# The output projection's sample rows on four column groups, and the router's passes in another order

## The chip, the cores and the metric

The kernel runs on one core of a Trainium2 chip. The metric is the device time of one execution in microseconds (us). A profile is of one execution, which has a time of its own.

## The reference, cut to what matters

One step of a decoder layer for a prompt of 1024 tokens and 8 samples of 4 new tokens (32 rows) with the same weights, all in float32. Model width 1024.

```python
def merge(...):                      # the three attentions' outputs, joined
    o = concatenate([o_fox, o_nsa, o_hg], -1)          # (tokens, 1024)
    return einsum('btc,cd->btd', o, w_out)             # output projection
x = layer_norm(ALPHA * x + merge(...), ln1_g, ln1_b)   # eps 1e-5
def route(x, router_w, router_bias):  # 16 experts in 4 groups, top 2
    s = sigmoid(x @ router_w)
    sb = s + router_bias
    gscore = sum(top_k(sb.reshape(n, 4, 4), 2)[0], -1)
    gsel = argmax(gscore, -1)
    _, idx = top_k(where(in group gsel, sb, NEG), 2)
    w = s * sum(one_hot(idx, 16), -2)
    return w / sum(w)
def moe_block(x, ...):                # each token through its two experts
    comb = route(x, router_w, router_bias)
    hh = silu(x @ w1[e]) * (x @ w3[e]) * comb
    return hh @ w2[e]
x = layer_norm(ALPHA * x + moe_block(x, ...), ln2_g, ln2_b)
```

The outputs are the new x of prompt and samples and the updated caches.

## The kernel before, in words

The program is written by hand for each engine: an instruction list for TensorE, ScalarE, VectorE, GpSimd (POOL) and the sync engine (SP), held together by semaphores. `e.wait_ge(*E.at(name))` waits for a named event, `.then_inc(*E.done(name))` raises it. Engines run their lists in order, so an instruction that waits holds all that stand behind it.

PSUM has eight banks in two rings of four: `vec`, which VectorE empties, and `act`, which ScalarE empties. `E.free(ring)` waits until the bank's last content was drained, `E.bank(ring)` takes the next bank, `E.filled` and `E.drained` say so to the other side; both sides pass through a ring in the same order of jobs.

The stages are: input projections and the HGRN2 scan, the attentions of the prompt, the output stage (`p5`), and the mixture of experts (`moe`). The change is in the output stage. Tokens lie in nine tiles: 0 to 7 are 128 prompt rows each, tile 8 the 32 sample rows. `X[:, t, :]` holds a tile's residual and then x1, the normalised result.

In the output stage TensorE goes through the tiles (line 1168 on): `project_out(t, half)` (line 1001) adds up 8 chunks of 128 channels into one bank of 512 output columns; the tile's token columns are the weights that are loaded, `Wo` is what moves. Between the products stands the attention of the samples, whose steps wait for VectorE and ScalarE, and which delivers tile 8's input during tile 5. `turn_x1(t)` (line 1135) transposes x1 of a tile, half into a `vec` bank and half into an `act` bank; both engines copy it to `x1T` (`transposed`, lines 1323 and 1649). `route_logits(g)` (line 1146) multiplies the router's weights, 16 columns padded to 32, with x1T of one group of tiles (`ROUTED`: 0 to 3, 4 to 5, 6 to 8) on four column groups of the array: chunk c writes PSUM partitions 32 (c mod 4) onward. ScalarE copies the four parts out (`logit_parts`, line 1540), `sum_logits` (line 1160) adds them by a product, ScalarE takes the exponential (`router_exp`, line 1546), and VectorE chooses the two experts of each token (`route`, line 2141).

VectorE adds the residual to each product (`add_residual`, line 2105) and normalises a tile (`normalise_tile`, line 2113): statistics of both halves, their aggregate, the variance plus eps, a first pass (x - mean) * gain, a wait for 1/deviation, and a second pass that ends in x1. 1/deviation comes from ScalarE as exp(-0.5 ln(v)) (`rstd_of`, line 1505). In ScalarE's list that stands behind the copies that are due in the same tile, at `t == 2` behind the eight copies of the samples' turned keys (line 1522).

GpSimd stores each tile of x1 to DRAM (line 2459). When the choices of all tiles are made, TensorE counts the tokens ahead of each (line 1210), VectorE works out places (from line 2213), GpSimd gathers rows for the first expert tiles, and the expert loop starts. SP loads the first expert's weights when the last output product is done (line 616) and the others when the experts are known (line 623).

Of the kernel before, what the change touches and what calls it, by code (L numbers as in the profile page):

```python
# [13 lines left out]
P = 128  # L14
# [36 lines left out]
ROUTED = (range(0, 4), range(4, 6), range(6, 9))  # L51
FIRST = 17
# [168 lines left out]
def program(nc, ctx, I, O_, known):  # L221
# [35 lines left out]
    eps_col, eps_out = z.take(1), z.take(1)  # L257
# [412 lines left out]
    def _(e):  # L670
# [330 lines left out]
        def project_out(t, half):  # L1001
            r = rows(t)
            if t == 0:
                e.wait_ge(*E.at(f"wo{half}_in"))
            e.wait_ge(*E.free("vec"))
            bk = E.bank("vec")
            for c in range(NC):
                src = oTh[:, c - 4, t * P:t * P + r] if c >= 4 else QT[:, c, t * P:t * P + r] if t < 8 else oTs[:, c, :]
                last = mm(bk[:r], src, Wo[half][:, c, :], start=c == 0, stop=c == NC - 1)  # L1009
            last.then_inc(*E.filled("vec", "projected out"))  # L1010

# [147 lines left out]

        def sum_logits(g):  # L1160
# [7 lines left out]
        for t in range(NT):  # L1168
            if t == 8:
                e.wait_ge(*E.at("sample attention done"))  # L1170
            project_out(t, 0)
            if t == 6:
                route_logits(0)
            if t == 7:
                route_logits(1)
            if t == 5:
                turn_sample_sums()
            if t == 8:
                turn_x1(7)
            project_out(t, 1)  # L1180
# [14 lines left out]
            if t == 6:  # L1195
                sum_logits(0)
                for x in ROUTED[1]:
                    turn_x1(x)
            if t == 7:
                sum_logits(1)  # L1200
                turn_x1(6)
        turn_x1(8)
        route_logits(2)
# [98 lines left out]
    def _(e):  # L1302
# [255 lines left out]
        for t in range(NT):  # L1558
# [13 lines left out]
            if t == 7:  # L1572
                logit_parts(1)
                router_exp(1)
                transposed(x1T, ("x1T by act", 2), [6])
            if t == 8:
                transposed(x1T, ("x1T by act", 2), [7])
            rstd_of("ln1", t)
        transposed(x1T, ("x1T by act", 2), [8])
# [64 lines left out]
    def _(e):  # L1644
# [460 lines left out]
        def add_residual(t, half):  # L2105
# [5 lines left out]
            stt(x, x, ALPHA, bk[:r], ALU.mult, ALU.add).then_inc(*E.drained("vec"))  # L2111

        def normalise_tile(tag, t, name, eps):
            x, r = X[:rows(t), t, :], rows(t)
            e.wait_ge(*E.own())
            for half in range(2):
                e.bn_stats(stats[:r, t, 6 * half:6 * half + 6], x[:, 512 * half:512 * half + 512]).then_inc(*E.done())
# [7 lines left out]
            e.wait_ge(*E.at(("rstd", tag, t)))  # L2125
# [49 lines left out]
        for t in range(NT):  # L2175
# [4 lines left out]
            if t == 7:  # L2180
                e.wait_ge(*E.at("router_in"))
# [360 lines left out]
```

## Time and profile before

| | |
|---|---|
| time, median of 3 runs | 1352.04 us (1351.51 to 1355.97) |
| the profiled execution | 1354.18 us |
| its span | 1352.3 us |
| PE busy, share of the span | 1230.2 us, 91% |
| DVE | 757.9 us, 56% |
| ACT | 411.6 us, 30% |
| POOL | 169.1 us, 13% |
| output products (L1009), 288 records | 128.2 us |

PE is TensorE, PEld its weight loads, DVE VectorE, ACT ScalarE. A float32 product leaves two records for each pass. The span is what the trace covers of the execution; the time is taken around it. Busy shares are means over stages with different limits, so what a change in one stage is worth is read in that stage: in the chain of waits, which follows the work that ended last back through whatever released it, and in the timelines of the engines.

### The profile page before, as it was taken

To read this page: it belongs to the slowest core of one execution; us is meant where nothing else is said; L and a number is where in the kernel's file an instruction comes from. 1 tells how busy PE (TensorE), PEld (TensorE's weight loads), DVE (VectorE), ACT (ScalarE), POOL (GpSimd) and SP (SyncE) were. 2 spreads that over 40 slices of the span, in tenths; PEclk is the share of its full clock that TensorE was granted. 3 is DMA by queue.
4 is the path that set the end of the run, shared out by engine and by line. 5 is a ranking of instruction groups with operands and counts; after the bars stand their busy time and mean duration, and the time that the engine had idled before them with its cause. 6 is when DMAs were issued, how large, how long until landed. Compare 5 with 4: busy or idle time off the path is not lost.

```text
span 1352.3 us, 19490 instructions
## 1 busy us (share of the span) xinstructions
PE 1230.2 (91%) x6850; PEld 743.8 (55%) x6850; DVE 757.9 (56%) x1772; ACT 411.6 (30%) x872; POOL 169.1 (13%) x177
## 2 busy tenths in 40 slices
PE   6999999999999999889898999999839999999880
PEld 4687777877876545656566664445324333333320
DVE  6844765755654102577778773434764433334766
ACT  4331422322322101346576771313201111111331
POOL 0121031220211000110000000000001111112323
PEclk8999999999999999989999999999958999999995
DMA  9840120130201303124110006400267977576974
GB/s 296 268 117 1 33 63 2 32 63 19 78 1 48 108 6 63 69 58 127 43 42 1 17 17 196 135 32 16 85 223 256 322 269 257 209 266 228 325 287 148
DMA packets 126245, 163.19 MB, mean 121 GB/s; under 512 B 31617, under 2 KB 100529, under 8 KB 126166
## 3 DMA queue, kind: packets, MB, share of 16 engines
q1 hardware_dynamic: 111014, 108.56, 26.3%
q0 software_dynamic: 15152, 53.60, 10.9%
q8 instruction: 47, 0.77, 0.2%
q14 instruction: 32, 0.26, 0.1%
HBM read 225.02 MB, written 36.45 MB: 193 GB/s over the span
## 4 chain that ended last, share of the span: by engine, by line
PE 74%; DVE 14%; DMA 5%; issue 3%; ACT 2%; POOL 1%; DVEq 0%; POOLq 0%; ACTq 0%
PE act L701 16%; PE vec L1256 10%; PE vec L1009 9%; PE vec L730 7%; PE vec L759 4%; PE act L934 4%; PE vec L922 3%; PE vec L1269 2%; PE act L1269 2%; DMA arena<-x_rows,arena 2%; PE act L946 2%; DMA out_y_prompt<-arena 2%; PE act L959 1%; DVE arena L1963 1%; PE vec L711 1%
## 5 line engine op out<-in xcount | busy, mean ns | idle before, releaser
L701 PE MATMUL act<-arena 128*128 128x352 f32 x768 | 238.6, 466 | 0.0
L701 PEld LDWEIGHTS act<-arena 128*128 128x128 f32 x768 | 145.2, 193 | 76.0 <-issue 3.1
L1256 PE MATMUL vec<-arena 128*64 128x512 f32 x768 | 174.3, 606 | 4.1 <-DMA arena<-in_exp_w 3.0
L1009 PE MATMUL vec<-arena 128*128 128x512 f32 (+1 forms) x288 | 128.2, 600 | 0.8 <-DVE arena L1988 0.8
L1256 PEld LDWEIGHTS vec<-arena 128*64 128x64 f32 x768 | 54.5, 139 | 107.1 <-issue 106.8
L730 PE MATMUL vec<-arena 128*128 128x512 f32 (+1 forms) x256 | 100.3, 546 | 0.0
L1009 PEld LDWEIGHTS vec<-arena 128*128 128x128 f32 (+1 forms) x288 | 51.5, 182 | 69.2 <-issue 67.3
L1502 ACT ACTIVATE arena<-arena 128x640 f32<-128x640 f32 (+15 forms) x128 | 81.3, 639 | 9.0 <-DVE arena L1963 8.9
L1963 DVE CUSTOM_DVE_ANT_0 arena<-vec,arena 128x128 f32<-128x128 f32 (+6 forms) x168 | 68.8, 430 | 24.6 <-PE vec L922 15.6
L2295 DVE TENSOR_SCALAR arena<-arena 128x256 f32<-128x256 f32 x24 | 7.1, 296 | 132.6 <-ACT arena L1593 132.5
L1493 ACT COPY arena<-act 128x512 f32<-128x512 f32 (+11 forms) x176 | 63.1, 428 | 54.4 <-PE act L934 54.1
L934 PE MATMUL act<-arena 128*128 128x128 f32 (+4 forms) x440 | 65.8, 286 | 13.8 <-DVE arena L1979 13.0
L922 PE MATMUL vec<-arena 64*128 64x512 f32 (+11 forms) x376 | 69.8, 454 | 2.9 <-ACT arena L1463 2.3
L730 PEld LDWEIGHTS vec<-arena 128*128 128x128 f32 x256 | 47.6, 190 | 44.3 <-issue 27.7
L1777 DVE COPY_PREDICATED arena<-arena,vec 128x512 f32<-128x512 int32 x64 | 44.6, 731 | 48.3 <-PE vec L759 46.5
L759 PEld LDWEIGHTS vec<-arena 128*128 128x128 f32 x512 | 61.9, 192 | 9.9 <-DVE arena L1760 3.8
L934 PEld LDWEIGHTS act<-arena 128*128 128x128 f32 (+4 forms) x440 | 46.9, 141 | 34.0 <-DVE arena L1979 20.9
L759 PE MATMUL vec<-arena 128*128 128x128 f32 x512 | 62.7, 276 | 3.0 <-DVE arena L1760 3.0
L711 PE MATMUL vec<-arena 128*128 128x128 f32 (+1 forms) x576 | 65.3, 275 | 0.0
L711 PEld LDWEIGHTS vec<-arena 128*128 128x128 f32 (+1 forms) x576 | 64.5, 183 | 1.3
L1755 DVE TENSOR_TENSOR arena<-arena 128x512 f32<-128x512 f32 (+1 forms) x28 | 28.4, 1015 | 55.6 <-PE vec L759 55.6
L1352 ACT ACTIVATE arena<-act,arena 128x352 f32<-128x352 f32 x36 | 19.9, 553 | 122.6 <-PE act L701 122.6
(427 smaller groups left out, 1887.0 us busy)
## 6 DMA issues: line engine op xcount, KB each, us to landing
arena<-in_exp_w SPq DMA_DIRECT2D x144, 1024.0 KB
y_rows<-arena POOLq DMA_DIRECT2D x24, 512.0 KB, 6.6
arena<-in_w_in SPq DMA_DIRECT2D x16, 512.0 KB, 6.7
arena<-in_x_prompt SPq DMA_DIRECT2D x8, 512.0 KB, 5.9
x_spill<-arena POOLq DMA_DIRECT2D x8, 512.0 KB, 4.0
arena<-x_spill SPq DMA_DIRECT2D x8, 512.0 KB, 5.2
arena<-in_cache_fox_kv SPq DMA_DIRECT2D x16, 256.0 KB, 3.3
x_rows<-arena POOLq DMA_DIRECT2D x8, 512.0 KB, 2.9
```

Source lines behind the costliest of these rows:

```text
L701: last = mm(bk[:, 0:n], W[k % 2][:, c, m * P:(m + 1) * P], xT[:, c, a:a + n], start=c == 0, stop=c == NC - 1)
L711: last = mm(bk[:r, o:o + P], xT[:, c, t * P:t * P + r], W[h % 2][:, c, 3 * P:4 * P], start=c == 0, stop=c == NC - 1)
L730: last = mm(bk[:r, 0:width], xT[:, c, t * P:t * P + r], w[:, c, 0:width], start=c == 0, stop=c == NC - 1)
L759: last = mm(bk[:, c * P:(c + 1) * P], a[:, ch], b[:, ch], start=True, stop=True)
L922: mm(bk[:, 0:n], q[s, h, i * P:(i + 1) * P], k[:, 0:n], start=True, stop=True).then_inc(*E.filled("vec", *events))
L934: last = e.transpose(bk[:n, c * P:(c + 1) * P], score_tiles(d)[j][:, (a + c) * P:(a + c) * P + n], ident)
L1009: last = mm(bk[:r], src, Wo[half][:, c, :], start=c == 0, stop=c == NC - 1)
L1256: last = mm(gu_bank[p][o], xgT[p][:, c, o], Wgu[:, slot, c, :], start=c == 0, stop=c == NC - 1)
L1269: last = mm(dn_bank[half][o], hT[p][:, f, o], Wd[:, slot, f, half * 512:(half + 1) * 512], start=f == 0, stop=f == 1)
L1493: e.copy(turned_tiles(d)[j][:w, a:a + k, :], bk[:w, 0:k * P].rearrange("p (c n) -> p c n", c=k)).then_inc(*E.drained("turned", ("pt", d, j)))
L1502: act(s, s, ACT.Exp, scale=-1.0, bias=sm_[:, least(i, kind, j):least(i, kind, j) + 1], accum_out=sm_[:, j:j + 1]).then_inc(*E.done(("exps" ...
L1963: ins = e.tensor_tensor_reduce(out=out, in0=in0, in1=bias, scale=1.0, scalar=prior, op0=ALU.add, op1=ALU.min, accum_out=sm_[:, col + m[j]: ...
```

## The change

The sample rows are projected by `project_samples`: in one bank, four column groups of 32 token columns, each against 256 of the 1024 output columns, between products of tile 6 and tile 7. VectorE adds the residual of each group from its own 32 partitions (`add_sample_residual`). All engines that follow the order of tiles take them in the order `SERVED`, tile 8 ahead of tile 7. The router passes of groups 0 and 1 run inside the products of tile 6, after four of the eight chunks, and their sums and turnings move with them; ScalarE and VectorE follow in their lists. The pass of group 2 is cut in two: tiles 6 and 8 ahead of the turning of tile 7, and tile 7 behind it, in the same bank. Statistics of a half tile are taken right behind that half's residual. For tile 7 the deviation comes from one Sqrt on ScalarE and a reciprocal on VectorE, and two one-column activations load the tables of Sqrt, ahead of it, and of Exp, behind it; they write two new columns that stand in front of the other buffers.

```diff
@@ -49,6 +49,7 @@
 GELU = 2 * HALF_GELU
 WINDOWS = NTOK // 16 + 16 * DB - 1
 ROUTED = (range(0, 4), range(4, 6), range(6, 9))
+SERVED = (0, 1, 2, 3, 4, 5, 6, 8, 7)
 FIRST = 17
 SK = PAST + NS
 SKC = SK + NCMPS
@@ -254,7 +255,7 @@
     C = {n: consts[:, a:a + w] for n, (a, w) in CONST.items()}
     ident, ones = C["ident"], C["ones"]
     ln_g, ln_b = z.take(D), z.take(D)
-    eps_col, eps_out = z.take(1), z.take(1)
+    eps_col, eps_out, spare = z.take(1), z.take(1), z.take(2)
     stats, mv, rstd = z.take(NT * 12, NT), z.take(NT * 2, NT), z.take(NT)
     LF, GT, tmp9 = z.take(NT * 4, NT), z.take(NT * 12, NT), z.take(NT * 16, NT)
     QTs = z.take(H * NS, H)
@@ -998,16 +999,28 @@
         e.wait_ge(*E.at("kv_out"))
         e.wait_ge(*E.at(("hgrn done", H - 1)))
 
-        def project_out(t, half):
+        def project_out(t, half, between=None):
             r = rows(t)
             if t == 0:
                 e.wait_ge(*E.at(f"wo{half}_in"))
             e.wait_ge(*E.free("vec"))
             bk = E.bank("vec")
             for c in range(NC):
-                src = oTh[:, c - 4, t * P:t * P + r] if c >= 4 else QT[:, c, t * P:t * P + r] if t < 8 else oTs[:, c, :]
+                src = oTh[:, c - 4, t * P:t * P + r] if c >= 4 else QT[:, c, t * P:t * P + r]
                 last = mm(bk[:r], src, Wo[half][:, c, :], start=c == 0, stop=c == NC - 1)
+                if c == 3 and between:
+                    between()
             last.then_inc(*E.filled("vec", "projected out"))
+
+        def project_samples():
+            e.wait_ge(*E.at("sample attention done"))
+            e.wait_ge(*E.free("vec"))
+            bk = E.bank("vec")
+            for c in range(NC):
+                src = oTh[:, c - 4, SEQ:NTOK] if c >= 4 else oTs[:, c, :]
+                for g in range(4):
+                    last = mm(bk[32 * g:32 * g + 32, 0:256], src, Wo[g // 2][:, c, g % 2 * 256:g % 2 * 256 + 256], start=c == 0, stop=c == NC - 1)
+            last.then_inc(*E.filled("vec"))
 
         def turn_sample_keys():
             e.wait_ge(*E.free("vec"))
@@ -1157,6 +1170,16 @@
                 last = mm(bk[o, 0:n], rw[:, c, :], x1T[:, c, a:a + n], start=c < 4, stop=c >= 4)
             last.then_inc(*E.filled("act"))
 
+        def late_logits(tiles, bk):
+            for t in tiles:
+                e.wait_ge(*E.at(("x1T by act", t)))
+                e.wait_ge(*E.at(("x1T by vec", t)))
+                a, n = (t - ROUTED[2][0]) * P, rows(t)
+                for c in range(NC):
+                    o = slice(32 * (c % 4), 32 * (c % 4) + 32)
+                    last = mm(bk[o, a:a + n], rw[:, c, :], x1T[:, c, t * P:t * P + n], start=c < 4, stop=c >= 4)
+            return last
+
         def sum_logits(g):
             e.wait_ge(*E.at(("logit parts", g)))
             e.wait_ge(*E.free("act"))
@@ -1165,19 +1188,15 @@
                 last = mm(bk[:rows(t), n * NE:(n + 1) * NE], parts[:, n * P:n * P + rows(t)], C["logit_sum"], start=True, stop=True)
             last.then_inc(*E.filled("act"))
 
-        for t in range(NT):
-            if t == 8:
-                e.wait_ge(*E.at("sample attention done"))
-            project_out(t, 0)
-            if t == 6:
-                route_logits(0)
-            if t == 7:
-                route_logits(1)
+        for t in range(7):
+            project_out(t, 0, (lambda: route_logits(0)) if t == 6 else None)
             if t == 5:
                 turn_sample_sums()
-            if t == 8:
-                turn_x1(7)
-            project_out(t, 1)
+            if t == 6:
+                sum_logits(0)
+                for x in ROUTED[1]:
+                    turn_x1(x)
+            project_out(t, 1, (lambda: route_logits(1)) if t == 6 else None)
             if t == 0:
                 turn_sample_keys()
             if t == 1:
@@ -1193,14 +1212,18 @@
                 for x in ROUTED[0]:
                     turn_x1(x)
             if t == 6:
-                sum_logits(0)
-                for x in ROUTED[1]:
-                    turn_x1(x)
-            if t == 7:
                 sum_logits(1)
-                turn_x1(6)
+        project_samples()
+        project_out(7, 0)
+        turn_x1(6)
+        project_out(7, 1)
         turn_x1(8)
-        route_logits(2)
+        ahead = E.jobs["act"] + 2
+        e.wait_ge(*E.at(("drained", "act", ahead - len(banks["act"]))))
+        late_logits((6, 8), banks["act"][ahead % len(banks["act"])])
+        turn_x1(7)
+        e.wait_ge(*E.free("act"))
+        late_logits((7,), E.bank("act")).then_inc(*E.filled("act"))
         sum_logits(2)
 
         e.wait_ge(*E.at("choices"))
@@ -1555,7 +1578,11 @@
                 last = act(rs[:NS, 8, :], bk[:NS, full * NE:n * NE], ACT.Exp, scale=-1.0)
             last.then_inc(*E.drained("act", ("router exp", g)))
 
-        for t in range(NT):
+        def deviation_of(t):
+            e.wait_ge(*E.at(("variance", "ln1", t)))
+            act(rstd[:rows(t), t:t + 1], rstd[:rows(t), t:t + 1], ACT.Sqrt).then_inc(*E.done(("deviation", "ln1", t)))
+
+        for t in SERVED[:-1]:
             if t == 1:
                 sparse_keys_turned()
             if t == 2:
@@ -1569,14 +1596,16 @@
                 logit_parts(0)
                 router_exp(0)
                 transposed(x1T, ("x1T by act", 1), ROUTED[1])
-            if t == 7:
                 logit_parts(1)
                 router_exp(1)
-                transposed(x1T, ("x1T by act", 2), [6])
+            rstd_of("ln1", t)
             if t == 8:
-                transposed(x1T, ("x1T by act", 2), [7])
-            rstd_of("ln1", t)
-        transposed(x1T, ("x1T by act", 2), [8])
+                transposed(x1T, ("x1T by act", 6), [6])
+                act(spare[:, 0:1], eps_col, ACT.Sqrt).then_inc(*E.done())
+        deviation_of(7)
+        act(spare[:, 1:2], eps_col, ACT.Exp).then_inc(*E.done())
+        transposed(x1T, ("x1T by act", 8), [8])
+        transposed(x1T, ("x1T by act", 7), [7])
         logit_parts(2)
         router_exp(2)
 
@@ -2109,12 +2138,22 @@
             e.wait_ge(*E.full("vec"))
             bk = E.job("vec")
             stt(x, x, ALPHA, bk[:r], ALU.mult, ALU.add).then_inc(*E.drained("vec"))
+            e.wait_ge(*E.own())
+            e.bn_stats(stats[:r, t, 6 * half:6 * half + 6], x).then_inc(*E.done())
+
+        def add_sample_residual():
+            e.wait_ge(*E.at("xres8_in"))
+            e.wait_ge(*E.full("vec"))
+            bk = E.job("vec")
+            for g in range(4):
+                x = X[:NS, 8, 256 * g:256 * g + 256]
+                stt(x, x, ALPHA, bk[32 * g:32 * g + 32, 0:256], ALU.mult, ALU.add).then_inc(*(E.done() if g < 3 else E.drained("vec")))
+            e.wait_ge(*E.own())
+            for half in range(2):
+                e.bn_stats(stats[:NS, 8, 6 * half:6 * half + 6], X[:NS, 8, 512 * half:512 * half + 512]).then_inc(*E.done())
 
         def normalise_tile(tag, t, name, eps):
             x, r = X[:rows(t), t, :], rows(t)
-            e.wait_ge(*E.own())
-            for half in range(2):
-                e.bn_stats(stats[:r, t, 6 * half:6 * half + 6], x[:, 512 * half:512 * half + 512]).then_inc(*E.done())
             e.wait_ge(*E.own())
             e.bn_aggr(mv[:r, t, :], stats[:r, t, :]).then_inc(*E.done())
             e.wait_ge(*E.own())
@@ -2122,7 +2161,13 @@
             e.wait_ge(*E.at(f"{tag}_in"))
             stt(x, x, mv[:r, t, 0:1], ln_g[:r], ALU.subtract, ALU.mult).then_inc(*E.done())
             e.wait_ge(*E.own())
-            e.wait_ge(*E.at(("rstd", tag, t)))
+            if t == 7:
+                transposed(x1T, ("x1T by vec", 8), [8])
+                e.wait_ge(*E.at(("deviation", tag, t)))
+                e.reciprocal(rstd[:, 7:8], rstd[:, 7:8]).then_inc(*E.done())
+                e.wait_ge(*E.own())
+            else:
+                e.wait_ge(*E.at(("rstd", tag, t)))
             stt(x, x, rstd[:r, t:t + 1], ln_b[:r], ALU.mult, ALU.add).then_inc(*E.done((name, t)))
 
         def step(ins, *ev_):
@@ -2172,30 +2217,28 @@
                 step(tt(csum[:, t + 1, :], csum[:, t, :], rm[:, t, :], ALU.add), *(["choices"] if t == 8 else []))
 
         sample_operands()
-        for t in range(NT):
+        for t in SERVED:
             if t == 3:
                 e.memset(rs, 0.0).then_inc(*E.done())
                 e.memset(rw[:, :, NE:], 0.0).then_inc(*E.done("router zeros"))
                 e.memset(csum[:, 0, :], 0.0).then_inc(*E.done())
-            if t == 7:
-                e.wait_ge(*E.at("router_in"))
-                route(ROUTED[0])
             if t == 8:
-                route(ROUTED[1])
-            add_residual(t, 0)
-            if t == 5:
-                sample_outputs()
-            if t == 8:
-                transposed(x1T, ("x1T by vec", 2), [7])
-            add_residual(t, 1)
+                add_sample_residual()
+            else:
+                add_residual(t, 0)
+                if t == 5:
+                    sample_outputs()
+                if t == 6:
+                    transposed(x1T, ("x1T by vec", 1), ROUTED[1])
+                    e.wait_ge(*E.at("router_in"))
+                    route(ROUTED[0])
+                if t == 7:
+                    transposed(x1T, ("x1T by vec", 6), [6])
+                add_residual(t, 1)
             if t == 2:
                 sample_scores()
             if t == 5:
                 transposed(x1T, ("x1T by vec", 0), ROUTED[0])
-            if t == 6:
-                transposed(x1T, ("x1T by vec", 1), ROUTED[1])
-            if t == 7:
-                transposed(x1T, ("x1T by vec", 2), [6])
             normalise_tile("ln1", t, "x1", EPS)
             if t == 0:
                 sample_keys()
@@ -2205,8 +2248,10 @@
                 sample_probs()
             if t == 4:
                 sample_sums()
+            if t == 6:
+                route(ROUTED[1])
         E.ev.at["x1 normalised"] = (E.key, E.ev.count[E.key])
-        transposed(x1T, ("x1T by vec", 2), [8])
+        transposed(x1T, ("x1T by vec", 7), [7])
         route(ROUTED[2])
         b3 = [P, NT, NE]
 
@@ -2456,7 +2501,7 @@
 
 
         E.stage("moe")
-        for t in range(NT):
+        for t in SERVED:
             e.wait_ge(*E.at(("x1", t)))
             e.dma_start(x1_rows[t * P:t * P + rows(t)], X[:rows(t), t, :]).then_inc(*E.moved("x1_stored", "x1 stored"))
 
```

## Rows read from the trace of the kernel before

**Rows 1.** The page's chain that ended last: shares of the span by engine.
```profile
PE 74%; DVE 14%; DMA 5%; issue 3%; ACT 2%; POOL 1%; DVEq 0%; POOLq 0%; ACTq 0%
```

**Rows 2.** The chain in order of time, output stage: start us, us, engine, line.
```profile
923.47 0.44 PE act L1143 x4
923.91 6.88 PE vec L1009 x16
930.79 1.86 PE act L1157 x16
932.65 7.08 PE vec L1009 x16
...
949.20 1.00 PE act L1157 x16
...
966.57 7.01 PE vec L1009 x16
...
973.68 0.69 DVE arena L2111
...
974.38 1.28 DVE arena L2117 x2
...
976.32 1.28 ACT L1510
...
985.26 0.20 DVE arena L2147
```

**Rows 3.** TensorE's timeline: start us, us, line, out<-in, form, count [idle before <-releaser].
```profile
848.80 2.12 PE L1033 MATMUL act<-arena 128*128 128x128 f32 x16 [0.77 <-ACT arena L1522]
...
864.61 1.94 PE L1065 MATMUL vec<-arena 128*32 128x256 f32 x32
...
980.67 2.15 PE L1157 MATMUL act<-arena 128*32 128x288 f32 x16 [0.36 <-ACT arena L1328]
983.34 1.26 PE L1165 MATMUL act<-arena 128*128 128x16 f32 x6 [0.52 <-ACT arena L1544]
...
1015.46 1.11 PE L1236 MATMUL act<-arena 128*128 128x128 f32 x4 [0.84 <-DMA arena<-x_rows,arena]
1016.37 1.06 PE L1236 MATMUL vec<-arena 128*128 128x128 f32 x4
```

**Rows 4.** VectorE's timeline, output stage.
```profile
921.13 1.32 DVE L1654 COPY arena<-vec 128x512 f32<-128x512 f32 x2
...
947.43 0.19 DVE L2147 TENSOR_SCALAR arena<-arena 128x64 f32<-128x64 f32 x1
...
955.07 0.69 DVE L2111 SCALAR_TENSOR_TENSOR arena<-arena,vec 128x512 f32<-128x512 f32 x1
...
960.20 0.21 DVE L2119 BATCH_NORM_AGGREGATE arena<-arena 128x2 f32<-128x12 f32 x1
...
963.66 0.17 DVE L2147 TENSOR_SCALAR arena<-arena 128x32 f32<-128x32 f32 x1
...
970.09 0.67 DVE L2111 SCALAR_TENSOR_TENSOR arena<-arena,vec 32x512 f32<-32x512 f32 x1
...
977.93 1.27 DVE L2126 SCALAR_TENSOR_TENSOR arena<-arena 32x1024 f32<-32x1024 f32 x1 [0.67 <-ACT arena L1510]
979.92 0.29 DVE L1654 COPY arena<-vec 128x128 f32<-128x128 f32 x1 [0.72 <-PE vec L1143]
```

**Rows 5.** Windows: us, busy PE, PEld, DVE, ACT, POOL, clock, DMA, GB/s.
```profile
974.00:979.00 5.00, 0.00 (x0) 0.00 (x0) 4.23 (x7) 1.69 (x3) 0.00 (x0) 0.71 0.81 261
979.00:980.50 1.50, 1.05 (x8) 0.92 (x8) 0.49 (x2) 0.15 (x1) 0.50 (x1) 0.50 1.09 348
```

**Rows 6.** ScalarE's timeline: one copy of a turned half tile.
```profile
966.61 0.59 ACT L1328 COPY arena<-act 128x512 f32<-128x512 f32 x1 [4.26 <-PE act L1143]
```

**Rows 7.** VectorE's groups by form, 813 to 1008 us: the reciprocal of one column.
```profile
L2072 DVE RECIPROCAL arena<-arena 128x1 f32<-128x1 f32 x4 | 0.7, 164 | 0.1
```

**Rows 8.** Line 1065 alone: its records' ns, least, median, most.
```profile
L1065 PE MATMUL vec<-arena x32: 377/380/404, 864.6 to 866.2; 128*32 128x256 f32 x32
```

## The prediction, made from the trace of the kernel before

> **What bounds the kernel now.** I read the chain of waits first. By its shares the end is set mostly by TensorE, then VectorE [rows 1], so a change pays where TensorE's queue gets shorter, or where VectorE holds it up. In order of time the chain through the output stage shows where: up to 973.58 us it is TensorE's own work, product after product, and after the last one, which ends at 966.57 + 7.01 = 973.58, it turns into a ladder: residual, statistics, root, normalisation, turning, router, choices [rows 2]. Each product of 8 passes over 512 columns takes 6.88 to 7.08 us, and the two of tile 8, which has 32 rows and not 128, take just as long (7.01). So two products of a quarter of the rows cost 14.02 us of a queue that is full. The timeline of TensorE gives the price of the other form and of the ladder's TensorE steps [rows 3], that of VectorE what it has to do beside the products [rows 4], and the windows the clock [rows 5]. Last I read single rows of ScalarE and of two lines [rows 6 to 8].
>
> **TensorE's queue up to the last product.** Four times, a pass of 128 x 32 weights over 256 columns, in turn on four column groups, is what line 1065 does: 32 records (two for each pass) in 1.94 us [rows 3]. project_samples issues 8 chunks x 4 groups = 32 passes, 64 records: 2 x 1.94 = 3.9 us. The bounds: four groups wholly side by side at the product's rate, 7.01 / 2 = 3.5 us; nothing side by side, the 14.02 us of before. I take 3.9, as the row has the same weights, width and rotation. The router passes of tiles 0 to 3 (1.86 us) and 4 to 5 (1.00 us) move, but stay in the queue. Today the product behind a router pass takes 7.08 instead of 6.88 [rows 2]; the second half of an interrupted product pays that 0.2 us in the same number of places. Turning tile 7 (two banks at 0.44, 0.9 us) leaves the queue ahead of the last product. So the last product, now (7, 1), ends at 973.58 - 14.02 - 0.9 + 3.9 = 962.55.
>
> No wait that is moved up stops TensorE, by this time. Product (6, 0) starts at 923.91 and has done four chunks at 927.3; the copies of tiles 0 to 3 that the pass inside it needs are out by 924.6, one 0.59 us copy [rows 6] behind the last turning at 923.91. Product (6, 1) ends one product earlier than today's second router pass (949.20 + 1.00), plus 0.2: 943.5. What VectorE and ScalarE owe its inner pass (tiles 4 and 5 turned) is out by 936. The sample rows wait for an attention result that is there since tile 5.
>
> **VectorE now comes late by 0.6 us.** Its list behind product (6, 0) is residual, half the statistics, two copies and the router's choice for tiles 0 to 3, 955.07 - 947.43 = 7.64 us [rows 4]. That runs from 935.75 to 943.4, so the residual of (6, 1) starts with its product at 943.6. From there the rows of tile 6 add up: residual to statistics 0.72, one half of the statistics 0.67 (the other half is done ahead), aggregate to the end of the normalisation 963.66 - 960.20 = 3.46, that is 948.5; the choice for tiles 4 and 5, 970.09 - 963.66 = 6.43, to 955.0. Now the sample rows: four residuals of 32 x 256 in place of two of 32 x 512. No row has that form. The nearest is 32 x 512 from PSUM, 0.67 [rows 4]: half of it each from below, all of it from above, 1.3 to 2.7 us for four; I take 1.5, as VectorE takes 0.17 us for 32 columns and 0.67 for 512 [rows 4], so 0.4 for 256, and neighbours overlap a little. Then both statistics 1.31 and 3.46: 961.26. Tile 7: residual 0.72, half the statistics 0.67, copy of tile 6 0.62 (two take 1.32), so the last residual starts at 963.27, though its product was there at 962.65. That 0.6 us is lost behind VectorE.
>
> A rule of the Trainium skill (TensorEngine Tiling (Array Packing), PSUM Bottleneck) speaks to just this: packing the array makes TensorE faster, but not the emptying of PSUM, which may become the bottleneck. Going by TensorE alone the gain would be 0.6 us more; no run yet shows which holds.
>
> **The last tile's ladder.** Today, from residual to the end of the normalisation: 973.68 [rows 2] to 977.93 + 1.27 = 979.20, 5.52 us, with 0.67 us of VectorE idle behind the first normalising pass [rows 4], because ScalarE takes a log, loads a table for 1.28 us, and takes an exponential [rows 2]. After: residual 0.72, half the statistics 0.67, aggregate, variance and first pass 1.6 as today (974.38 + 1.28 to 977.93 - 0.67), so 966.26; copy of tile 8 0.29 [rows 4], reciprocal 0.16 [rows 7], second pass 1.28: x1 of tile 7 at 967.98, 4.71 us. The square root (0.2 us, its table loaded ahead at about 960.5, when ScalarE has nothing else) is done long before the first pass is over. The waits that are added hold little: behind VectorE's wait for the root stand only the reciprocal and the pass. Behind ScalarE's reload of the exponential's table (965.2 to 966.7) stands the copy of tile 8, 0.27, so that its logits run until 967.6, before x1 of tile 7. If that cover goes, it costs what the load is late. Gain up to here: 979.20 - 967.98 = 11.22 us.
>
> **From x1 to the router's choice.** Today 985.26 - 979.20 = 6.06 us for 32 columns of turning and 288 of logits. After, 128 columns of turning and 128 of logits, on a TensorE that has had almost nothing to do since 963.9. Its clock today: full (2.4 GHz) up to the last product, 0.71 granted from 974 to 979 and 0.50 (1.2 GHz) behind [rows 5], so it fell about 2.1 us into those 5, some 2.5 us after the last product. The pause ahead of turning tile 7 is 964 to 968, so I take 1.2 GHz. At that level one bank of four turnings takes 1.11 and two overlap to 2.0 [rows 3]; the copy 0.59; the logits 2.15 x 128 / 288 = 1.0 (between that and the whole 2.15); from the end of the logits to the choice 985.26 - 982.82 = 2.44 as today; with three hand-overs 6.18 us. That is 0.12 us dearer than today: 0.3 us more in the copy and 0.9 more in the turning stand against 1.15 less in the logits. Gain 11.1 us.
>
> **A stall that goes, early on.** TensorE idles 0.77 us at 848.03 until ScalarE's copies drain [rows 3]; these stand behind the root of tile 1, which stands behind its statistics. Half of the statistics now run beside the product, 0.65 us earlier, so 0.65 of the 0.77 go. What is late next there is TensorE's own writing of the fourth bank.
>
> **Costed at nothing:** the stores of x1 in the new order on POOL's queue (the 512 KB of tile 7 come last, where 128 KB did, some 28 us before the first gather waits for them); SP's first expert load, which waits for the last product and moves up with it; and the eight bytes by which the two spare columns move all buffers behind them. What follows the choices hangs on them and moves up as a whole.
>
> **The sum.** 11.1 + 0.65 = 11.75 us. The profiled execution took 1354.18 us (span 1352.3 and 1.9 around it); it would take 1342.4. It lies 2.1 above the median of the runs, 1352.04, which I forecast from: 1340.3.
>
> **The rivals.**
> - The clock does not fall in the shorter pause, as late logits stand in it. Turning 0.95 instead of 2.0, logits 0.5 less, the last sums half of 1.26 [rows 3]: 2.05 us more, 1338.2. For it: a pause of 4 and not 5.7 us. Against: today it fell after 2.5. Chance 0.12.
> - The column groups do not run side by side. 32 passes of 256 columns at the product's rate are the 14.0 us of before; the last product ends at 972.7, x1 at 977.5, and 1.7 - 0.12 + 0.65 = 2.2 us remain: 1349.8, no change that counts. Against it: line 1065. Chance 0.05.
> - Slower: each record of the sample product waits for the end of the one before it. A record of line 1065 lasts 380 ns [rows 8]; 64 are 24.3 us. The last product ends at 983.0, x1 comes at 987.8, 8.6 late, less 0.65 and plus 0.12: 1360.1. It decides from 16.3 us for project_samples (3.9 + 0.6 + 11.75), 0.25 us a record. For it: these passes add to a bank that four groups share; against it, line 1065 does too, at 0.06 a record. Chance 0.03.
> - The change does not do what it says at tile 1: ScalarE paces TensorE at that bank anyway and the 0.65 us stay: 1341.0. Chance 0.03.
> - A table switch keeps ScalarE for longer than its load. Then the copy of tile 8 comes later, its logits end at 968.5 and tile 7's turning waits 0.5: 1340.8. Against it: the load of 976.32 ends at 977.60 [rows 2], and the pass that waits for the exponential behind it starts at 977.93 [rows 4]. Chance 0.03. The Trainium skill (ScalarE: Activation LUTs, What ACT_TABLE_LOAD costs) counts about 1.28 us of load and 1.38 us of drain for every switch; the trace agrees with the load and shows no such drain.
>
> **How the numbers follow.** The forecast has 0.74. Below it lie the full clock (2.05) and cheaper residuals (0.2), 1338, and a little for the spread of the runs. Above it residuals of 0.67 each (1.2), logits that do not shrink with their width (1.15) and the stall that stays (0.65): 3 us, 1343.3, and a little again. Range 1337 to 1344.5; it leaves out the cases in which the groups do not overlap. A measurement of this kernel tells about 0.3% (4 us) from no change. Faster by more: 0.74 + 0.12 + 0.03 + 0.03 = 0.92; within: 0.05; slower: 0.03.
>
> **What would show it.** In the changed kernel's trace: 64 records of the sample product in 3.7 to 4.1 us; no TensorE pause between 813 and its last full product, which ends near 962 (the stall at line 1033 is under 0.2); the residual of (7, 1) released by VectorE's own work, not by the product; 1.2 GHz at the turning of tile 7; the router's last choice starting near 973.5. Wrong would be: a pause inside products (6, 0) or (6, 1), a sample product of over 5 us, or a time after the choices that does not move with them.

## The result and the profile after

The changed kernel took 1347.31 us (median of 6 runs, 1344.02 to 1350.22); beside it the kernel before took 1355.49 (6 runs, 1351.51 to 1357.63). The ratio is 0.9947, with an interval of 0.9928 to 0.9967: faster, by 4.5 to 9.8 us. The forecast was 1340.3, with a range of 1337 to 1344.5, and a saving of 11.75. The time is missed by 7.0 us and the saving by 3.6.

The page's chain hardly changes its shares; compare [rows 1]. Its lines, and the first and last product of the output stage, say where to look:

```profile
PE 74%; DVE 15%; DMA 5%; issue 3%; ACT 3%; POOL 0%; DVEq 0%; POOLq 0%; ACTq 0%
```

TensorE's timeline of the kernel after (start us, us, line, out<-in, form, count, idle before and its releaser), from the first output product to the product that counts the choices (a line at the edge of the window asked for counts only what lies in it):

```profile
822.78 1.56 PE L1010 MATMUL vec<-arena 128*128 128x512 f32 x3 [0.75 <-DVE arena L2017]
...
878.24 14.03 PE L1010 MATMUL vec<-arena 128*128 128x512 f32 x32
...
950.39 3.66 PE L1022 MATMUL vec<-arena 128*32 128x256 f32 x64
953.98 7.15 PE L1010 MATMUL vec<-arena 128*128 128x512 f32 x16
...
961.84 7.05 PE L1010 MATMUL vec<-arena 128*128 128x512 f32 x16
...
974.99 1.12 PE L1156 MATMUL vec<-arena 128*128 128x128 f32 x4 [0.56 <-DVE arena L2171]
975.89 1.06 PE L1156 MATMUL act<-arena 128*128 128x128 f32 x4
977.68 1.08 PE L1180 MATMUL act<-arena 128*32 128x128 f32 x16 [0.73 <-ACT arena L1351]
979.27 1.25 PE L1188 MATMUL act<-arena 128*128 128x16 f32 x6 [0.51 <-ACT arena L1567]
988.41 0.85 PE L1233 MATMUL vec<-arena 128*128 128x144 f32 x2 [7.89 <-DVE arena L2217]
```

The first output product, the fourth pair and the counting product of the kernel before:

```profile
813.91 1.56 PE L1009 MATMUL vec<-arena 128*128 128x512 f32 x3 [0.75 <-DVE arena L1988]
...
869.95 15.72 PE L1009 MATMUL vec<-arena 128*128 128x512 f32 x32
...
992.73 0.85 PE L1210 MATMUL vec<-arena 128*128 128x144 f32 x2 [8.13 <-DVE arena L2172]
```

The first output product and the counting product cut each execution in three, and the cut decides the case:

| us | up to the first output product | output stage to the choices | from there to the end |
|---|---|---|---|
| before | 813.9 | 178.8 | 359.6 |
| after | 822.8 | 165.6 | 360.0 |

The output stage gained 13.2 us. The stretch ahead of it, where the change does no more than move the buffers by two columns, lost 8.9. Of the 13.2, 1.7 are not the change's either: the fourth pair of products, at about 870 us, took 15.72 us in this execution of before, with a granted clock of 0.57 from 870 to 874, and 14.03 at full clock in the one of after. The changed kernel too has executions with the slow pair (e1 and i1 below). I take it out of every stage below (177.1 for before; "corrected").

The windows show what happened ahead of the stage. Columns are the window, its length, busy time (and records) of PE, PEld, DVE, ACT and POOL, the granted clock, the DMA share and GB/s. First the kernel before, then after:

```profile
590.00:600.00 10.00, 9.93 (x57) 5.40 (x55) 7.81 (x39) 6.17 (x23) 0.00 (x0) 0.81 0.06 3
600.00:610.00 10.00, 7.89 (x66) 5.73 (x63) 8.82 (x31) 5.65 (x17) 1.56 (x1) 1.00 0.08 7
```

```profile
590.00:600.00 10.00, 10.00 (x39) 5.01 (x39) 5.55 (x31) 4.90 (x19) 0.00 (x0) 0.50 0.06 3
600.00:610.00 10.00, 9.98 (x44) 6.16 (x42) 4.97 (x22) 4.29 (x13) 0.00 (x0) 0.51 0.08 7
```

At this place the prompt's attention starts, and TensorE has pauses of up to 2.4 us between short products. In both executions its clock falls to 1.2 GHz (0.50) near 583 us. In the one of before it is back at 2.4 GHz at about 594, in the one of after at about 610: the same products, 39 records against 57 in the same 10 us. TensorE's timelines put most of the loss here: one product (line 922 before, 923 after, 64*128 64x384) starts at 591.04 and at 591.15, its next of this form at 607.54 and at 614.53, and at the first output product the two executions are 8.9 us apart. First before, then after:

```profile
591.04 1.65 PE L922 MATMUL vec<-arena 64*128 64x384 f32 x4
...
607.54 1.06 PE L922 MATMUL vec<-arena 64*128 64x384 f32 x6
```

```profile
591.15 1.65 PE L923 MATMUL vec<-arena 64*128 64x384 f32 x4
...
614.53 1.06 PE L923 MATMUL vec<-arena 64*128 64x384 f32 x6
```

So 6.9 of the 8.9 us stand between these two lines.

### The profile page after: what moved, and what is told of

It reads as the page before. It is cut to its first block, busy times and chain, and to the rows that moved or that the text cites. A ratio compares the mean times of both kernels' runs of the same rounds, so it can differ in the third digit from the quotient of the medians.

```text
span 1348.4 us, 19622 instructions
## 1 busy us (share of the span) xinstructions
PE 1226.4 (91%) x6914; PEld 744.8 (55%) x6914; DVE 761.3 (56%) x1775; ACT 411.7 (31%) x873; POOL 166.4 (12%) x177
## 4 chain that ended last, share of the span: by engine, by line
PE 74%; DVE 15%; DMA 5%; issue 3%; ACT 3%; POOL 0%; DVEq 0%; POOLq 0%; ACTq 0%
PE act L702 16%; PE vec L1279 10%; PE vec L731 7%; PE vec L1010 7%; PE vec L760 4%; PE act L935 4%; PE vec L923 4%; PE vec L1292 2%; PE act L1292 2%; PE act L947 2%; DMA arena<-y_rows,arena 2%; PE act L960 2%; DMA arena<-x_rows,arena 1%; PE vec L712 1%; DMA out_y_prompt<-arena 1%
## 5 line engine op out<-in xcount | busy, mean ns | idle before, releaser
L1010 PE MATMUL vec<-arena 128*128 128x512 f32 x256 | 112.9, 594 | 0.8 <-DVE arena L2017 0.8
L731 PE MATMUL vec<-arena 128*128 128x512 f32 (+1 forms) x256 | 100.3, 546 | 0.0
L1010 PEld LDWEIGHTS vec<-arena 128*128 128x128 f32 x256 | 47.4, 189 | 58.2 <-issue 56.8
L923 PE MATMUL vec<-arena 64*128 64x512 f32 (+11 forms) x376 | 75.2, 483 | 1.6 <-ACT arena L1486 0.9
L731 PEld LDWEIGHTS vec<-arena 128*128 128x128 f32 x256 | 47.6, 190 | 44.3 <-issue 27.7
L760 PEld LDWEIGHTS vec<-arena 128*128 128x128 f32 x512 | 61.9, 192 | 9.3 <-DVE arena L1789 3.2
L712 PEld LDWEIGHTS vec<-arena 128*128 128x128 f32 (+1 forms) x576 | 64.5, 183 | 1.3
```

Of the source, the lines that this page charges most:

```text
L712: last = mm(bk[:r, o:o + P], xT[:, c, t * P:t * P + r], W[h % 2][:, c, 3 * P:4 * P], start=c == 0, stop=c == NC - 1)
L731: last = mm(bk[:r, 0:width], xT[:, c, t * P:t * P + r], w[:, c, 0:width], start=c == 0, stop=c == NC - 1)
L760: last = mm(bk[:, c * P:(c + 1) * P], a[:, ch], b[:, ch], start=True, stop=True)
L923: mm(bk[:, 0:n], q[s, h, i * P:(i + 1) * P], k[:, 0:n], start=True, stop=True).then_inc(*E.filled("vec", *events))
```

## The experiments

My theory from these two traces: the stage does what was forecast, and the miss lies in how executions differ ahead of it, by chance. The rivals: the change itself slows the attention's start, for instance by the eight bytes by which its two spare columns move every buffer; or a part of the stage gains less, and another more, than forecast.

**The changed kernel again (e1_again, i1_third), the kernel before again (i0_before).** No edit.

> The changed kernel once more. Its trace so far: 822.78 us up to the first output product (813.91 in the kernel before), 165.6 from there to the product behind the choices (178.8 before), 360.0 from there to the end (359.6 before). Theory A: what the change does is the stage in the middle, 11 to 13 us less in each execution; what stands ahead of it varies by several us from one execution to the next, with the TensorE clock at the start of the attention, and has nothing to do with the change. Then this trace's first stretch is not 822.8 again but anywhere from 811 to 823, the middle 165 to 167, and the ratio to the kernel before lies between 0.990 and 0.996. Theory B: the change itself slows the first stretch, in every execution by 4 to 9 us, by its two new columns, which move all other buffers by 8 bytes. Then the first stretch is 818 to 823 again.

Measured: 1343.5 us (6 runs, 1342.02 to 1345.2) beside 1355.43 (23 runs, 1348.79 to 1359.86), ratio 0.9923 (0.9894 to 0.9952). In its trace the first output product stands at 811.41, so the 8.9 us are not the change's.

```profile
811.41 4.14 PE L1010 MATMUL vec<-arena 128*128 128x512 f32 x9 [0.75 <-DVE arena L2017]
...
978.75 0.85 PE L1233 MATMUL vec<-arena 128*128 128x144 f32 x2 [7.89 <-DVE arena L2217]
```

The stage is 167.3 us, and 165.7 corrected, as in the first trace.

> The changed kernel a third time. It was measured twice: 1347.3 us (six runs, 1344.0 to 1350.2) and 1343.5 (six, 1342.0 to 1345.2), with the same 165.6 us from the first output product to the choices, once a product slowed to half clock is taken off. If the first measurement fell on long first stretches: this one lies at 1342 to 1346, ratio to the kernel before 0.990 to 0.994. If two levels belong to the kernel: near 1347 again, 0.9945 or above.

Measured: 1344.76 us (6 runs, 1342.05 to 1349.7) beside 1354.42 (17 runs), 0.9945 (0.9924 to 0.9967); up to the stage 811.6, stage 165.7 corrected.

> The kernel before itself, for a second trace. First stretch anywhere from 811 to 823 us; from the first output product to the choices 177.2, or 178.8 if a product is slowed; the times spread over 10 us, 1349 to 1360, ratio 1.000.

Measured: 1355.17 us (12 runs, 1351.17 to 1357.85), 1.0007 (0.9992 to 1.0023); up to the stage 812.8, stage 177.1 corrected. With all runs of the two kernels taken together, before has a median of 1355.5 (73 runs, 1348.8 to 1361.9), and after 1344.7 (18 runs): 10.8 us apart (the means 1355.0 and 1345.2, 9.9). So the three runs that the forecast started from, median 1352.04, lay 3.5 low.

**The two spare columns alone (e2_columns).** The kernel before with

```diff
-    eps_col, eps_out = z.take(1), z.take(1)
+    eps_col, eps_out, spare = z.take(1), z.take(1), z.take(2)
```

> The kernel before with nothing but the two spare columns in front of the other buffers. Theory A: the same as the kernel before, ratio 0.998 to 1.002; first stretch anywhere from 811 to 823 us. Theory B: slower by 4 to 9 us, ratio 1.003 to 1.007, first stretch 818 to 823.

Measured: 1355.11 us (12 runs), ratio 0.9999 (0.9975 to 1.0023). Moving the buffers costs nothing that these runs can tell; that rival falls.

**The pauses at the attention's start filled (f1_before_filled, f2_after_filled).** In both kernels alike TensorE multiplies constants into a bank that nobody reads, five passes in each of two pauses (the last comment is not in the code):

```diff
+        def fill(passes):
+            e.wait_ge(*E.free("vec"))
+            bk = E.banks["vec"][(E.jobs["vec"] + 1) % 4]
+            for _ in range(passes):
+                mm(bk[:, 0:256], ident, consts[:, 0:256], start=True, stop=True)
...
+                fill(5)                 # ahead of each of two waits
```

> The kernel before, with ten idle products (128 x 128 against 256 columns, into a bank that the next step overwrites) in the two pauses of TensorE at the start of the attention, ahead of which its clock falls to 1.2 GHz at 583 us in both traces; it came back at 594 in the kernel before and at 610 in the changed one. Theory A: the clock stays at 2.4 GHz there, or falls for less; faster than the kernel before by 2 to 6 us (ratio 0.9955 to 0.9985), and its runs lie closer together. Theory B has no part in this; then the ratio is 1.000 to 1.003.

> The changed kernel with the same idle products. Theory A: with the varying clock gone from both, the difference to the kernel before with the same filling is the forecast's 11 to 12 us, ratio to the unfilled kernel before 0.987 to 0.990. Theory B: the difference between the two filled kernels stays at 6 to 8 us.

Measured: 1350.56 us for before filled (12 runs), ratio 0.9972 (0.9951 to 0.9992), and 1339.42 for after filled (6 runs, 1336.88 to 1341.71), 0.989 (0.986 to 0.992). The two differ by 11.1 us. The windows from 574 to 630 of before, after, and the two filled kernels in this order:

```profile
574.00:630.00 56.00, 47.13 (x336) 33.11 (x336) 44.46 (x172) 28.24 (x91) 7.68 (x10) 0.88 0.24 58
```

```profile
574.00:630.00 56.00, 47.63 (x266) 31.95 (x266) 39.64 (x145) 22.34 (x75) 8.04 (x9) 0.70 0.23 56
```

```profile
574.00:630.00 56.00, 49.26 (x342) 35.01 (x344) 45.14 (x171) 28.24 (x89) 10.29 (x14) 0.94 0.28 73
```

```profile
574.00:630.00 56.00, 50.76 (x366) 35.12 (x364) 46.86 (x177) 30.53 (x98) 4.88 (x3) 0.94 0.23 50
```

The clock is higher with the pauses filled, and both medians fall by 4 to 5 us. The one profiled execution of f1 doesn't show that gain by itself: its product ahead of the first pause starts at 575.89 us, 2.6 later than in before, and the first output product at 814.01, 0.1 later; so it made up 2.5 us between the two. That filling helps, the times show. That the clock is its means, all twelve traces together bear out. From the product ahead of the first pause (the second of 128*128 128x193) to the first output product, the nine without filling take 240.6 us where the granted clock from 574 to 630 was 0.88 (three traces), 240.4 to 243.4 at 0.85 (three), 244.2 at 0.79 (two) and 249.8 at 0.70 (after). The three filled ones, f1, f2 and h1 below, take 238.1 to 240.1 at 0.94 to 0.97. That product itself starts anywhere from 567.4 to 575.9 us, so executions differ ahead of this place too; I have no cause for that part. The stages of f1 and f2 are 177.3 and 165.6 us.

**The sample rows by plain products (e4_plain_samples).** The changed kernel with the four column groups undone, and the rest left, the place in front of tile 7 too:

```diff
-        project_samples()
+        e.wait_ge(*E.at("sample attention done"))
+        project_out(8, 0)
+        project_out(8, 1)
...
-                add_sample_residual()
+                add_residual(8, 0)
+                add_residual(8, 1)
```

> The changed kernel with the sample rows projected as in the kernel before, by two products of 512 columns, at their new place in front of tile 7; everything else as changed. Stretch from the first output product to the product behind the choices: 165.6 us in the changed kernel, 177.2 in the kernel before where no product was slowed. If the column groups carry the gain: two products cost 14.0 in place of 3.6, and VectorE, 1.36 late at the last residual, is no longer late: 174.6. If the new order of the router's passes and of the tiles carries it: 167 or less.

Measured: 1352.41 us (10 runs) beside 1356.36, ratio 0.9972 (0.9954 to 0.9989). TensorE's timeline:

```profile
943.78 21.02 PE L1010 MATMUL vec<-arena 128*32 128x512 f32 x48
...
965.51 7.05 PE L1010 MATMUL vec<-arena 128*128 128x512 f32 x16
...
990.92 0.85 PE L1235 MATMUL vec<-arena 128*128 128x144 f32 x2 [7.89 <-DVE arena L2219]
```

The 48 records of 21.02 us are the two products of tile 8 and the first of tile 7, so the two cost 14.0 where line 1022 took 3.6. The stage is 174.8 corrected (expected 174.6). So of the 11.5 us the column groups bring 9.1, and order, early statistics and the last root 2.4. The next two runs take out the statistics and the root (1.1 and 0.45 us); no run changes the order alone.

**The early statistics alone (g1_stats_together).** The changed kernel with both halves of the statistics back in the normalising step (`normalise_tile`, tiles 0 to 7):

```diff
-            e.wait_ge(*E.own())
-            e.bn_stats(stats[:r, t, 6 * half:6 * half + 6], x).then_inc(*E.done())
...
+            if t < 8:
+                for half in range(2):
+                    e.bn_stats(stats[:r, t, 6 * half:6 * half + 6], x[:, 512 * half:512 * half + 512]).then_inc(*E.done())
...
```

> The changed kernel with the statistics of both halves taken behind the second residual again, for all prompt tiles. If TensorE's early stall hangs on them: the pause at the turning of the samples' keys is 0.77 us again (0.18 in the changed kernel), and the stretch from the first output product to the choices grows from 165.6 by that 0.6 and by 0.65 for tile 6 on VectorE's list, to 166.9. If not: 165.6 to 166.2, and the pause stays under 0.3.

Measured: 1343.06 us, one run; stage 166.7 (expected 166.9), that is 1.1 more. The early stall is back, by TensorE's timeline of this kernel and then of after:

```profile
848.46 2.12 PE L1046 MATMUL act<-arena 128*128 128x128 f32 x16 [0.77 <-ACT arena L1545]
...
980.27 0.85 PE L1233 MATMUL vec<-arena 128*128 128x144 f32 x2 [7.88 <-DVE arena L2219]
```

```profile
857.08 2.12 PE L1046 MATMUL act<-arena 128*128 128x128 f32 x16 [0.18 <-ACT arena L1545]
```

0.77 against 0.18 us: 0.59 of the 1.1 is the early stall, as forecast (0.65). The rest isn't where I expected it, on VectorE's list for tile 6: the last residual starts no later behind its product than in after. It stands in the last tile, where x1 comes 5.35 us after that residual and not 4.75.

**The last root as the others (g2_root_as_others).** The changed kernel with ln and exp for tile 7:

```diff
-        deviation_of(7)
-        act(spare[:, 1:2], eps_col, ACT.Exp).then_inc(*E.done())
+        rstd_of("ln1", 7)
...
```

> The changed kernel with the last tile's root taken as for the other tiles (logarithm, table load, exponential), without the two table loads ahead. If the root by square root gives nothing, as the forecast has it: x1 of the last tile comes 0.0 to 0.3 us later against its residual (4.75 us in the changed kernel), the stretch to the choices stays at 165.6 to 166.0. If the removed table load counts in full: 1.3 us later, 166.9.

Measured: 1343.75 us, one run; stage 166.1 corrected (expected 165.6 to 166.0). VectorE's timeline of this kernel, the last pass of tile 7:

```profile
965.43 1.29 DVE L2165 SCALAR_TENSOR_TENSOR arena<-arena 128x1024 f32<-128x1024 f32 x1 [0.27 <-ACT arena L1533]
```

VectorE waits 0.27 us for ScalarE here, and x1 of tile 7 is out 4.92 us after its last residual starts, against 4.75: the Sqrt brings 0.17 by this path. Another 0.28 of the 0.45 lies ahead of ScalarE's next exponential, of this kernel and then of after:

```profile
972.70 0.20 ACT L1575 ACTIVATE arena<-act 128x32 f32<-128x32 f32 x1 [1.69 <-PE act L1188]
```

```profile
980.62 0.20 ACT L1575 ACTIVATE arena<-act 128x32 f32<-128x32 f32 x1 [1.40 <-PE act L1188]
```

The kernel before, which takes the root in the same way, has 1.69 there too. So this part goes with the form of the root, but I have no cause for it.

**A better version (h1_choice_split).** In the trace of after VectorE comes late to the last residual (next section). This is f2 with the choice for tiles 4 and 5 cut in two; its second part, 1.97 us, goes behind tile 7 (cut; the comment is not in the code):

```diff
-                route(ROUTED[1])
+                route(ROUTED[1], "early")
...
+                route(ROUTED[1], "late")     # ahead of route(ROUTED[2])
```

> The changed kernel with the idle products at the start of the attention, and with the last 1.97 us of the router's choice for tiles 4 and 5 moved on VectorE's list from in front of the sample rows to behind the copy of tile 7, where VectorE waits 4.1 us for the router. If VectorE bounds the last residual: it starts at its product's end and no longer 1.36 us behind it, and the stretch to the choices shrinks from 165.6 to 164.3; the time is 1.3 us below the filled changed kernel (1339.4), which the trace can tell and the times hardly. If not: the stretch stays at 165.6 or grows by the 1.97.

Measured: 1337.99 us (5 runs, 1334.46 to 1339.57), ratio to before 0.9859 (0.9834 to 0.9884): the lowest median of all, but its runs overlap those of f2, so the stage has to decide. It is 164.55 us (expected 164.3), 1.07 less than in f2. VectorE's timeline:

```profile
960.66 0.69 DVE L2148 SCALAR_TENSOR_TENSOR arena<-arena,vec 128x512 f32<-128x512 f32 x1 [0.73 <-PE vec L1018]
...
971.47 0.19 DVE L2201 TENSOR_SCALAR arena<-arena 128x48 f32<-128x48 f32 x1 [2.27 <-ACT arena L1586]
```

The last residual now waits for its product (0.73 us); in after the product waits for VectorE.

## Why the prediction was wrong, step by step

All stages side by side, corrected where the fourth pair of products was slow:

| kernel | to the stage | stage | behind |
|---|---|---|---|
| before; i0; f1 | 813.9; 812.8; 814.0 | 177.1; 177.1; 177.3 | 359.6; 361.3; 360.7 |
| e2 (columns) | 817.0 | 177.2 | 359.9 |
| after; e1; i1 | 822.8; 811.4; 811.6 | 165.6; 165.7; 165.7 | 360.0; 362.0; 361.3 |
| f2 (filled) | 810.8 | 165.6 | 361.0 |
| e4 (plain samples) | 814.5 | 174.8 | 360.3 |
| h1 (choice split) | 814.4 | 164.6 | 358.7 |

**The step that failed is the last of the sum:** "It lies 2.1 above the median of the runs, 1352.04, which I forecast from: 1340.3", and in the range "a little for the spread of the runs". Three runs were taken for the kernel's time. It is 1355.5 by 73 runs, 3.5 higher, and the profiled execution, 1354.18, was the better base. And "a little" came to about 1 us at either end of the range. 1355.5 less 11.75 is 1343.8, and the 18 runs of the changed kernel have a median of 1344.7.

The other half of the miss is that single executions differ by over 10 us without any edit (1348.8 to 1361.9), so that six runs could centre at 1347.3 and six others at 1343.5. The profiled one of the first six had lost 8.9 us ahead of the stage, most of it at the place above. That those six lay high as a group goes with a low clock. The record lists the mean granted clock of each execution, and five of the six had 0.946 to 0.949, where the six of e1 had 0.951 to 0.953. In the 18 executions of after, 0.946 goes with 1349.7 and 1350.2 us, 0.949 with 1344.7 to 1347.8, and 0.952 with 1342.0 to 1344.7; the kernel before shows the same slope, about 1 us for 0.001. What decides when the clock falls and comes back stays open.

The mechanism was right, and so was its size: 11.5 us between the stages, against 11.75. By the steps below, the last residual came 0.32 us later than forecast, the ladder took 0.04 more, the choice came 0.20 sooner behind it, and 0.06 less of the stall went.

VectorE's timeline of after, where it answers to the forecast's steps (compare [rows 4]):

```profile
961.62 1.76 DVE L2150 SCALAR_TENSOR_TENSOR arena<-arena,vec 32x256 f32<-32x256 f32 x4
...
970.18 0.68 DVE L2140 SCALAR_TENSOR_TENSOR arena<-arena,vec 128x512 f32<-128x512 f32 x1
...
971.94 1.28 DVE L2162 SCALAR_TENSOR_TENSOR arena<-arena 128x1024 f32<-128x1024 f32 x1
973.25 0.29 DVE L1683 COPY arena<-vec 128x128 f32<-128x128 f32 x1
973.46 0.15 DVE L2167 RECIPROCAL arena<-arena 128x1 f32<-128x1 f32 x1
973.64 1.29 DVE L2171 SCALAR_TENSOR_TENSOR arena<-arena 128x1024 f32<-128x1024 f32 x1
...
980.91 0.19 DVE L2192 TENSOR_SCALAR arena<-arena 128x48 f32<-128x48 f32 x1 [4.07 <-ACT arena L1578]
```

- The sample product: 3.9 us forecast, 3.59 measured (950.39 to 953.98), near the bound of four groups wholly side by side, 3.5. Its 64 records have no waits between them.
- VectorE late by 0.6: right in kind, 1.36 in size. The last product is out at 968.82, its residual starts at 970.18. Counted from product (6, 0), which TensorE starts at 923.75 in before and at 930.34 in after, the product came 0.3 sooner than forecast and the residual 0.3 later. The four sample residuals took 1.76 (1.5 forecast); the list ahead of them was on time (961.62 against 955.0 and the 6.59 between the two starts). The rule of the Trainium skill that stood there (TensorEngine Tiling (Array Packing), PSUM Bottleneck) is borne out: h1 takes work out of VectorE's list, and the stage gains 1.07.
- The ladder from the last residual to x1 of tile 7: 4.71 forecast, 4.75 measured (970.18 to 974.93). The Sqrt runs beside the first pass and the reciprocal stands behind it, and nothing waits.
- From x1 to the choice: 6.18 forecast, 5.98 measured (974.93 to 980.91), at 1.2 GHz as forecast (0.50 granted from 975 to 976, below): the two turnings take 1.12 and 1.06 as in [rows 3], and the logits 1.08 by their width. The 0.20 stand behind the logits: from their end to the choice 2.15 us, where 2.44 was taken over from before. g2, with the older root, has 2.43.
- The early stall: 0.77 to 0.12 forecast, 0.18 measured.

The window of after in which the first turning of tile 7 runs (columns as above):

```profile
975.00:976.00 1.00, 1.00 (x5) 1.00 (x6) 0.00 (x0) 0.00 (x0) 0.56 (x1) 0.50 1.08 347
```

One sum of the forecast is off: the three parts of the first rival add up to 2.2 us and not 2.05, which moves that rival by 0.1.

The rivals: the clock did fall in the shorter pause; the groups run side by side; records don't wait for each other; and the table switch keeps ScalarE no longer than its load. ScalarE's timeline of after:

```profile
967.33 1.28 ACT L1604 ACT_TABLE_LOAD   x1
...
972.05 0.20 ACT L1583 ACTIVATE arena<-arena 128x1 f32<-128x1 f32 x1 [3.23 <-DVE arena L2160]
972.27 1.28 ACT L1606 ACT_TABLE_LOAD   x1
973.57 0.20 ACT L1606 ACTIVATE arena<-arena 128x1 f32<-128x1 f32 x1
```

The load ends at 973.55, and the next activation starts at 973.57. What hangs on the choices moved up with them, but the stretch behind took 360.0 to 362.0 us in four traces with the changed stage and its x1 stores (after, e1, i1, f2), against 359.6 to 361.3 in four with the old one (before, i0, f1, e2): perhaps 0.7 us given back, which is within what executions differ by.

## What to carry to other kernels

Cut the two traces at points that both kernels have, ahead of the change and behind it, and judge the change by the stretch between them: there it showed 11.5 us to 0.2, once a product slowed by the clock was taken out, where whole times showed 8.2, 11.9 and 9.7 in three comparisons. A forecast of a whole time needs a base of many runs, and its range must hold their spread. Put each execution's granted clock beside its time before you explain a difference. A short product of few rows is worth packing where TensorE's queue is full, and then the engine that empties the banks is late next.

## What the runs showed of the hardware

- With the same instructions ahead, TensorE stayed at 1.2 GHz for about 11 us in one execution (583 to 594) and 27 in another (583 to 610). Over the same products the second execution lost 6.9 us (591 to 614). By whole executions, 0.001 of mean granted clock goes with about 1 us (18 of after, 67 of before that list it).
- Ten passes that compute nothing, put into two pauses, raised the granted clock there: 0.94 to 0.97 in three traces with them, 0.70 to 0.88 in nine without. They made the kernel before faster: 0.9972 (0.9951 to 0.9992). Over the whole execution it was 0.956 to 0.961 in the 12 runs of f1, and 0.949 to 0.956 in the 67 of before.
- Weights of 32 columns on four column groups: 64 records in 3.59 us against 14.0 for the same sums one group at a time, 3.9 times as fast. VectorE pays for the form: four residuals of 32 x 256 take 1.76 us, where two of 32 x 512 would take 1.34 by [rows 4].
